# Weights stored as one long run per partition, modulation rows loaded in pairs, and a new order of work

### Which function is being tuned?

```python
mod = c_act @ w_ada + b_ada                          # (B, 6D): shift, scale, gate, twice
h = rmsnorm(x, norm_mix_g) * (1 + sc1) + sh1
x_rnn, y_rnn, u_pool, g_a, g_b = split(h @ w_in)     # D = 1024 columns each
xr = causal_conv(x_rnn, conv_w, conv_b)              # width 4, along the sequence
hr = rg_lru(xr, w_rg_a, w_rg_x, a_param)             # h_t = a_t h_(t-1) + sqrt(1 - a_t^2) i_t x_t
branch_a = (gelu(y_rnn) * hr) @ w_branch_a
branch_b = multiscale_pool(u_pool, w_pool) @ w_branch_b
merged = sigmoid(g_a) * branch_a + sigmoid(g_b) * branch_b
x = x + gt1 * (merged @ w_out)
h = rmsnorm(x, norm_mlp_g) * (1 + sc2) + sh2
x = x + gt2 * (square(relu(h @ w_up)) @ w_down)
out = rmsnorm(x, final_g)
```

### What was edited?

`kernel()` lays each weight out on the host so that what one partition receives is contiguous in DRAM: `runs` turns (8 x 128, n) into (128, 8, n). `w_x` is split into four blocks of 256 columns, each contiguous. The two modulation vectors' rows are interleaved, so that one transfer of 1 MB brings both rows of a block; `ada` becomes 8 tiles of 8 KB a partition in place of 16. The DRAM-to-DRAM casts of the MLP weights go by 16 partitions with 32 KB each, not by 128 partitions with 4 KB. The bytes moved are the same. Besides, the order of the calls is changed on every engine from about the third tile on.

```diff
-    w_in = din("w_in", [D, 5 * D])
-    w_uT = din("w_uT", [D, D])
-    w_ra = din("w_ra", [D, 256])
+    w_xi = din("w_xi", [4, P, 8, 256])
+    w_yi = din("w_yi", [P, 8, D])
+    w_uT = din("w_uT", [P, 8, D])
+    w_ra = din("w_ra", [P, 8, 256])
...
-        ada = [at(f"ada{j}", [P, D], F32, D0 + j * 4 * K1) for j in range(16)]
+        ada = [at(f"ada{j}", [P, 2, D], F32, D0 + j * 8 * K1) for j in range(8)]
...
-        w_x = at("w_x", [P, 8, D], BF16, U0)
+        w_x = at("w_x", [P, 4, 8, 256], BF16, U0)
...
             def load_x(b):
                 if b == 0:
-                    g.wait_ge(q_ada[4], 32)
-                g.dma_start(out=w_x[:, :, b * 256:(b + 1) * 256], in_=w_in[:, b * 256:(b + 1) * 256].rearrange("(k p) n -> p k n", p=P)).then_inc(q_wx[b], 16)
+                    g.wait_ge(q_ada[4], 16)
+                g.dma_start(out=w_x[:, b], in_=w_xi[b]).then_inc(q_wx[b], 16)
...
-                g.dma_start(out=w_gx[:], in_=w_rx.rearrange("(k p) n -> p k n", p=P)).then_inc(s["q_wg"], 16)
+                g.dma_start(out=w_gx[:], in_=w_rx).then_inc(s["q_wg"], 16)
...
-                g.dma_start(out=wuT[:, 4 * h:4 * h + 4, :], in_=w_uT[512 * h:512 * h + 512, :].rearrange("(k p) n -> p k n", p=P)).then_inc(s["q_wuT"], 16)
+                g.dma_start(out=wuT[:, 4 * h:4 * h + 4, :], in_=w_uT[:, 4 * h:4 * h + 4, :]).then_inc(s["q_wuT"], 16)
...
             def cast(k):
                 grp, i = divmod(k, 8)
-                rows = slice(i * P, (i + 1) * P)
+                rows = slice(i * 16, (i + 1) * 16)
...
-                    g.dma_start(out=q_up[u, :, i, :], in_=w_up[rows, u * D:(u + 1) * D]).then_inc(q_cup[u], 16)
+                    g.dma_start(out=q_up[u, rows, :], in_=w_up[u, rows, :]).then_inc(q_cup[u], 16)
...
-            def load_ada(j):
-                src = (1024 + j // 2 * P) if j % 2 == 0 else j // 2 * P
-                e.dma_start(out=ada[j][:], in_=w_adaT[src:src + P, :]).then_inc(q_ada[j // 2], 16)
+            def load_ada(c):
+                e.dma_start(out=ada[c][:], in_=w_ada1[:, c]).then_inc(q_ada[c], 16)
...
             load_ada(0)
+            load_xs(0)
             load_ada(1)
-            load_xs(0)
+            load_xs(1)
             load_ada(2)
+            load_xs(2)
             load_ada(3)
-            load_xs(1)
-            load_ada(4)
-            load_ada(5)
-            load_xs(2)
-            load_ada(6)
-            load_ada(7)
             load_xs(3)
-            for k in range(8, 16):
+            for k in range(4, 8):
                 load_ada(k)
```

Of the new order, a stretch of TensorE's list:

```diff
             u_half(0, 1, 0)
+            gates(6, 0)
             u_half(0, 1, 1)
+            widen()
             u_half(0, 2, 0)
+            gate_b(0, 0)
+            gates(6, 1)
             u_half(0, 2, 1)
             u_half(0, 3, 0)
+            for k in range(0, 3):
+                transpose(4, k)
+            gates(7, 0)
+            for k in range(3, 8):
+                transpose(4, k)
             u_half(0, 3, 1)
-            gate_b(0, 0)
-            transpose(4, 0)
-            gates(5, 1)
-            transpose(4, 1)
-            widen()
-            for k in range(2, 8):
-                transpose(4, k)
+            gates(7, 1)
             for k in range(0, 4):
                 pool_win(0, k)
-            gates(6, 0)
+            project_x(8, 0)
```

```diff
+    def runs(w):
+        return np.ascontiguousarray(np.asarray(w, f32).reshape(-1, P, w.shape[-1]).transpose(1, 0, 2))
...
+        "w_xi": np.stack([runs(w_in0[:, q * 256:(q + 1) * 256]) for q in range(4)]),
+        "w_yi": runs(w_in0[:, D:2 * D]),
...
+        "w_up": np.stack([np.stack([runs(w_up0[:, q * D + h * 512:q * D + h * 512 + 512]) for h in range(2)], axis=1).reshape(P, 8 * D) for q in range(4)]),
+        "w_dn": np.stack([runs(w_dn0[q * D:(q + 1) * D, :]).reshape(P, 8 * D) for q in range(4)]),
+        "w_ada1": np.ascontiguousarray(np.stack([runs(w_adaT[D:2 * D]), runs(w_adaT[0:D])], axis=2)),
+        "w_adaL": np.ascontiguousarray(w_adaT[2 * D:]),
```

More of the change, by code:

```diff
@@ L402, in up @@
                 b = take(("up", m, n))
-                group(b, [(wup[q][:, k, j * P:(j + 1) * P], h2T[m][:, k, :]) for k in range(8)], s["p_up"])
+                group(b, [(wup[q][:, j // 4, k, (j % 4) * P:(j % 4 + 1) * P], h2T[m][:, k, :]) for k in range(8)], s["p_up"])
                 free_when[b] = (s["a_ff"], 32 * m + n + 1)
@@ L487, in tensor @@
             u_half(-1, 0, 0)
-            for k in range(0, 5):
-                transpose(3, k)
+            transpose(3, 0)
+            gates(5, 0)
+            transpose(3, 1)
+            transpose(3, 2)
             project_x(7, 0)
+            transpose(3, 3)
+            transpose(3, 4)
+            gates(5, 1)
             transpose(3, 5)
             transpose(3, 6)
-            gates(5, 0)
             project_x(7, 1)
@@ L531, in tensor @@
                 transpose(5, k)
+            gates(8, 0)
+            transpose(5, 3)
+            transpose(5, 4)
             project_x(9, 0)
-            for k in range(3, 7):
+            for k in range(5, 8):
                 transpose(5, k)
+            branch_b(0, 5)
+            u_half(1, 0, 0)
             project_x(9, 1)
[L536 to L539, removed]
             u_half(1, 0, 1)
@@ L560, in tensor @@
                 pool_win(1, k)
-            project_x(11, 0)
+            gates(9, 0)
             for k in range(3, 7):
                 pool_win(1, k)
+            project_x(10, 0)
+            pool_win(1, 7)
+            gates(9, 1)
+            project_x(10, 1)
+            gate_b(1, 0)
+            branch_b(1, 0)
+            gate_b(1, 1)
+            branch_b(1, 1)
+            gate_b(1, 2)
+            branch_b(1, 2)
+            gates(10, 0)
+            project_x(11, 0)
             project_x(11, 1)
@@ L566, in tensor @@
                 transpose(6, k)
-            gates(10, 0)
+            gates(10, 1)
             for k in range(4, 8):
                 transpose(6, k)
[L570 to L575, removed]
             gate_b(1, 3)
+            branch_b(1, 3)
+            gate_b(1, 4)
+            branch_b(1, 4)
+            gates(11, 0)
             project_x(12, 0)
+            gates(11, 1)
             project_x(12, 1)
[L579 to L582, removed]
             gate_b(1, 5)
+            branch_b(1, 5)
+            gate_b(1, 6)
+            branch_b(1, 6)
+            gate_b(1, 7)
+            branch_b(1, 7)
+            gates(12, 0)
             transpose(7, 0)
             transpose(7, 1)
-            gates(11, 1)
-            transpose(7, 2)
             project_x(13, 0)
+            for k in range(2, 6):
+                transpose(7, k)
             project_x(13, 1)
-            for k in range(3, 7):
-                transpose(7, k)
-            gates(12, 0)
+            transpose(7, 6)
             transpose(7, 7)
-            branch_b(1, 4)
-            gate_b(1, 6)
+            gates(12, 1)
             u_half(2, 0, 0)
@@ L663, in tensor @@
             gate_b(3, 0)
-            gates(17, 1)
             branch_b(2, 7)
+            gate_b(3, 1)
             for k in range(0, 3):
                 pool_win(3, k)
[L668 to L672, removed]
+            gates(18, 1)
+            for k in range(3, 7):
                 pool_win(3, k)
             project_x(20, 0)
+            pool_win(3, 7)
+            gates(19, 0)
+            project_y(16, 0)
             project_x(20, 1)
@@ L838, in tensor @@
             mix_out(1, 2, 0)
+            branch_a(3, 0)
+            gate_a(3, 2)
             mix_out(1, 2, 1)
+            for k in range(0, 8):
+                transpose2(0, k)
+            branch_a(3, 1)
+            gate_a(3, 3)
             branch_a(3, 2)
             gate_a(3, 4)
+            mix_out(1, 3, 0)
             branch_a(3, 3)
             gate_a(3, 5)
-            for k in range(0, 8):
-                transpose2(0, k)
-            mix_out(1, 3, 0)
-            mix_out(1, 3, 1)
             branch_a(3, 4)
             gate_a(3, 6)
+            mix_out(1, 3, 1)
+            mix_out(2, 0, 0)
             branch_a(3, 5)
@@ L1144, in scalar @@
             evict_u(-1, 0, 0)
-            for k in range(0, 4):
+            for k in range(0, 3):
                 evict_hT(3, k)
             tanh_gate(5, 0)
+            evict_hT(3, 3)
+            tanh_gate(5, 1)
+            evict_x(7, 0)
+            decay(5)
+            evict_x(7, 1)
             square_x(4, 0)
-            evict_x(7, 0)
-            evict_x(7, 1)
             evict_u(-1, 0, 1)
             square_x(4, 1)
+            squares(4)
             evict_u(0, 0, 0)
+            squares(5)
             evict_u(0, 0, 1)
+            roots(5)
+            tanh_gate(6, 0)
             evict_u(0, 1, 0)
@@ L1184, in scalar @@
             square_x(5, 3)
-            tanh_b(0, 3)
-            decay(6)
-            tanh_b(0, 4)
-            tanh_b(0, 5)
+            for k in range(3, 6):
+                tanh_b(0, k)
             for k in range(0, 4):
```

(287 more changed lines are left out.)

860 lines of the change are left out of this document (385 added, 475 removed).

### What does the profiler show before the change?

How to read it: one execution, slowest core, us unless ns; L and a number is a source line. 1 busy time by engine, 2 the same in 40 slices (tenths; PEclk the granted TensorE clock), 3 DMA queues, 4 the chain that set the end, 5 groups by cost and what they waited for, 6 DMA issues and landing times.

```text
span 1174.2 us, 16376 instructions; the slowest of 8 cores (1164.5 to 1174.2 us)
## 1 busy us (share of the span) xinstructions
PE 1061.2 (90%) x5154; PEld 494.7 (42%) x5256; DVE 643.3 (55%) x916; ACT 643.1 (55%) x954; POOL 212.7 (18%) x291
## 2 busy tenths in 40 slices
PE   0467899999899997898989999999999999999997
PEld 0233344444444443343434445444444444444443
DVE  4577956698978788899977987003101310130022
ACT  3268788887657587768565245640462056107610
POOL 1313312243304444304221111000000000000000
PEclk9978999999999999998999999999999999999999
DMA  9999243158999899959974989802001200110111
GB/s 281 222 187 193 83 161 126 55 114 189 220 193 174 170 171 163 141 136 52 84 111 131 273 272 297 270 36 72 37 1 37 90 18 1 72 54 19 36 46 63
DMA packets 62739, 148.29 MB, mean 126 GB/s; under 512 B 6848, under 2 KB 22592, under 8 KB 61120
## 3 DMA queue, kind: packets, MB, share of 16 engines
q1 hardware_dynamic: 38336, 111.79, 31.6%
q0 software_dynamic: 24320, 35.46, 25.5%
HBM read 157.52 MB, written 41.95 MB: 170 GB/s over the span
## 4 chain that ended last, share of the span: by engine, by line
PE 71%; issue 8%; DVE 7%; ACT 6%; DMA 6%; POOL 2%; SPq 1%; DVEq 0%; ACTq 0%; POOLq 0%
PE ps L226 50%; PE ps L414 19%; DMA xt<-xin 3%; DMA ada<-w_adaT 2%; DVE xr L1821 2%; DMA w_x<-w_in 1%; POOL thi L2612 1%; DVE thi L1854 1%; DVE thi L1844 1%; DVE xr L1831 1%; PE ps L237 1%; DVE xn L1798 1%; ACT xr L951 1%; ACT a L984 1%; ACT thr L964 0%
## 5 line engine op out<-in xcount | busy, mean ns | idle before, releaser
L226 PE MATMUL ps<-h2T,wup 128*128 128x512 bf16 x1003 | 220.7, 379 | 1.1
L414 PE MATMUL ps<-wdn,ff 128*128 128x512 bf16 x1003 | 220.4, 379 | 1.1
L1950 DVE TENSOR_TENSOR ps<-ps,gtb 128x512 f32<-128x512 f32 x32 | 22.4, 700 | 331.6 <-PE ps L414 331.6
L414 PEld LDWEIGHTS ps<-wdn,ff 128*128 128x128 bf16 x1024 | 100.2, 98 | 120.8
L226 PEld LDWEIGHTS ps<-h2T,wup 128*128 128x128 bf16 x1024 | 100.1, 98 | 120.6
L1821 DVE SCALAR_TENSOR_TENSOR xr<-ps,vecs,xr 128x511 f32<-128x511 f32 (+2 forms) x192 | 131.8, 740 | 17.4 <-ACT xr L951 17.2
L1062 ACT ACTIVATE junk<-x1r 128x1024 bf16<-128x1024 f32 x16 | 16.9, 1057 | 206.5 <-DVE x1r L1954 206.5
L1854 DVE TENSOR_TENSOR_SCAN thi<-thr,hst,thi 128x512 f32<-128x512 f32 x64 | 96.3, 1533 | 19.0 <-POOL thi L2612 19.0
L1044 ACT ACTIVATE ps<-ps 128x512 f32<-128x512 f32 x128 | 74.5, 582 | 54.5 <-PE ps L226 54.4
L2575 POOL TENSOR_SCALAR stat<-stat 128x1 f32<-128x1 f32 (+1 forms) x47 | 13.4, 285 | 497.2 <-ACT junk L1062 322.7
L2612 POOL TENSOR_TENSOR thi<-thi,a 128x1024 f32<-128x1024 f32 x32 | 78.6, 2464 | 112.9 <-ACT a L984 111.3
(11 more groups left out here) (142 smaller groups left out, 1469.8 us busy)
## 6 DMA issues: line engine op xcount, KB each, us to landing
wTb<-w_adaT SPq DMA_DIRECT2D x32, 512.0 KB, 9.6
xt<-xin SPq DMA_DIRECT2D x29, 512.0 KB, 5.7
ada<-w_adaT SPq DMA_DIRECT2D x16, 512.0 KB, 17.9
q_up<-w_up POOLq DMA_DIRECT2D x32, 256.0 KB, 13.6
q_dn<-w_dn POOLq DMA_DIRECT2D x32, 256.0 KB, 19.8
x1b<-xin SPq DMA_DIRECT2D x16, 512.0 KB, 8.9
wup<-q_up SPq DMA_DIRECT2D x8, 1024.0 KB, 15.0
q_x<-x1b SPq DMA_DIRECT2D x16, 512.0 KB, 13.2
```

Source lines behind the costliest of these rows:

```text
L226: ins = pe.matmul(ps[b][:, lo:hi], lhsT=l, rhs=r_, start=(i == 0), stop=(i == len(pairs) - 1))
L414: ins = pe.matmul(ps[b][:, :], lhsT=ff[(32 * m + n) % NRING][:, i * P:(i + 1) * P], rhs=wdn[q][:, j, hs], start=(n == 0), stop=(n == 31))
L1950: v.tensor_tensor(out=ps[b][:, :], in0=ps[b][:, :], in1=gtb2[:, hs], op=ALU.mult).then_inc(s["d_o1"], 1)
```

### What were the times without the change?

| | before |
|---|---|
| time, median of 3 runs | 1176.73 us (1173.24 to 1298.09) |
| the profiled execution's own time | 1175.86 us |
| its span on the slowest core | 1174.2 us (cores: 1164.5 to 1174.2) |
| TensorE matmul busy | 1061.2 us, 90% |
| VectorE busy | 643.3 us, 55% |
| ScalarE busy | 643.1 us, 55% |
| GpSimd busy | 212.7 us, 18% |
| DMA | 62739 packets, 148.29 MB |

### What happened to the run time?

Slower: a run takes 0.66% more time than it did.

The changed kernel takes 1183.4 us (median of 5 runs, 1180.7 to 1184.22) against 1175.1 us before: ratio 1.0066, 95% interval 1.0044 to 1.0088. It is slower by 0.7%, where 1156 us was forecast. Executions in which one die ran at a lower clock are left out of all ratios; in one experiment (the new order alone) that leaves two executions and no interval.

A forecast was written before the change was run, and what follows sets the result against it. The prediction took data to bound the kernel before 120 us and TensorE, with small gaps, after it. From 1176.7 us it took off 20 us for the earlier tile of x, giving 1156 us, range 1136 to 1180.

The forecast's parts named there:

- the head is bound by data and that its chain of waits runs through a row tile of x: Before 120 us: data is the limit; waits run through modulation rows until 31.5 us, w_x until 44.5, x until 77.1.
- long runs would bring the software queue's read rate per engine near that of the hardware queue: Software queue: long runs should bring an engine's 14.8 GB/s read near the hardware queue's 18.8 GB/s.
- engine time freed by this brings x sooner: In the head: cheaper weight packets should let the tile of x land 17 to 22 us sooner, a few of these lost.
- the fall from 309 GB/s with modulation rows to 180 GB/s with cast weights: In the head: the rate falls from 309 GB/s to 180 as soon as the cast weight loads run.
- The tile of x that lands at 77 us should land at 55 to 60, on the path: In the head: a gain of 17 to 22 us, less a few as VectorE becomes the limit.
- the 7168 pieces of 512 B would take half their time: Pieces of w_x, gate and pool weights, nearly all in the head: half their time saved, about 25 us of all engines.
- The up and down casts get cheaper too, but TensorE hardly waits for them: nothing to gain: Casts of the up and down weights: cheaper, but no gain in time, since TensorE hardly waits for them.
- Modulation rows in pairs change little: Modulation loads: pairing rows changes little, since all eight blocks must land.
- The new order, taken at zero plus or minus 12 us: Changed order of work: no net effect on the time, plus or minus 12 us.
- gaps of 15 us in the VectorE-heavy middle: Slower case: gate matmuls ahead of VectorE products that come no sooner add 15 us beyond the head's gain, 1192 us.

### Why was the prediction wrong?

The changed kernel took 1183.4 us against 1175.1 us, where 1156 us was forecast. The main cause is the length of the packets on the software queue, which carries the weights. Long weight packets hold back the small transfers of the hardware queue that the engines wait for: row tiles of x in the head, the first 120 us, and in the old order of work late modulation rows too. With the new layouts alone, in the old order, the kernel took 1189.71 us, ratio 1.0120 (1.0103 to 1.0138). With the same layouts and order, but 64 B of padding that cuts every weight's run back to its old length, it took 1172.06 us, ratio 0.9981 (0.9965 to 0.9996). Against the kernel before, measured beside each, that is 13.3 us slower and 2.6 us faster. Both runs are in the old order. In the new order the head's loss goes with the layouts as well: TensorE starts on the second tile of x at 76.9 to 80.0 us over the cores without them, at 83.6 to 86.2 us with them. What the layouts cost there in time is not settled, as the last point says.

Point by point:

- That the head is bound by data and that its chain of waits runs through a row tile of x was right: in the changed kernel TensorE again waits for that tile, only longer, 11.12 us in place of 4.61 us on core 2.
- That long runs would bring the software queue's read rate per engine near that of the hardware queue was right by the packets' own times: 35.46 MB in 3830 us of packet time is 9.3 GB/s stored, 18.5 GB/s read an engine, where 14.8 was measured and 18.8 hoped for.
- The step that failed is the next one: that engine time freed by this brings x sooner. Two things were wrong in it. First, the fall from 309 GB/s with modulation rows to 180 GB/s with cast weights was taken for lost rate, but the weights are counted as bf16 stored, and twice that is read. Counted as read, the kernel before moved (2 x 7.74 + 7.10) MB in the 72 us from 28 to 100 us on core 2, 314 GB/s. From 44 to 70 us, where its weight packets stored 528 B in the mean, it was 295 GB/s, against 346 GB/s while the hardware queue ran alone (4.15 MB from 20 to 32 us). So there was little to free, 15% in that stretch and not the two fifths that 309 and 180 suggest, and the long runs did free it: the changed kernel reads 339 GB/s there, and 336 GB/s from 28 to 100 us, 7% more than before. Second, all that was gained went to the weights, and a quarter of x's share with it: in these 26 us the software queue stored 3.69 MB in place of 2.88, the hardware queue moved 1.44 MB of x in place of 1.92.
- "The tile of x that lands at 77 us should land at 55 to 60, on the path" was the term of about 20 us. It landed at 81.4 us, later and not sooner. With every weight's run cut short again x had 2.10 MB in the same 26 us, and the tile was there before 69.78 us. The two padding runs price this in the old order: with only the late weights cut short the kernel was 8.5 us slower than before, with the head's cut too it was 2.6 us faster, so the head's long runs cost about 11 us.
- The estimate behind it, that the 7168 pieces of 512 B would take half their time, about 25 us of all engines, is fair as a sum: at the 102 ns that a packet of that queue took from 28 to 100 us they are 46 us. But not half was saved: from 44 to 70 us the packet time for each MB stored fell by a third (98.2% of 16 x 26 us over 2.88 MB, 84.7% over 3.69 MB).
- "The up and down casts get cheaper too, but TensorE hardly waits for them: nothing to gain" overlooked that they could cost. Their long packets, with those of the other late weights, let VectorE wait for modulation rows: 9.8 to 19.0 us over the cores with the layouts alone, 2.5 to 5.2 us with the late weights' runs cut short. In time that is about 13.3 - 8.5 = 4.8 us, a rough figure: the two ratios, 1.0120 (1.0103 to 1.0138) and 1.0084 (1.006 to 1.0108), have intervals that just overlap.
- Modulation rows in pairs change little: nothing speaks against it. They are still in the run of 1172.06 us, but were not tried by themselves.
- The new order, taken at zero plus or minus 12 us: with the long runs it gave back 5.0 us (13.3 us slower without it, 8.3 us with it), so without it the forecast would have been further off. Alone it was not settled; two executions took 1180.25 and 1184.78 us, no faster than the kernel before, while single cores ended at 1154 us. The forecast's own way to be slower, gaps of 15 us in the VectorE-heavy middle, has a likeness in the changed kernel, a wait of TensorE of 16.4 us on core 2. But VectorE stood there for a modulation row from DRAM, not for gate matmuls put ahead of its products. In the new order such waits are not shown to come from long packets alone: with the old layouts they were 4.5 to 25.2 us over the cores.

How a long packet delays the other queue is argued, not shown: if an engine takes packets from its queues in turn, a row of x waits behind a weight packet of 437 ns (74.7% of 16 x 72 us over 1969 packets) in the changed kernel and of 102 ns before. The Trainium skill says as much (DMA: Bandwidth & Descriptors, section Queues, rings and completion order): each engine goes round its queues and changes over only at packet boundaries. The changed split and its undoing by padding agree with that rule: from 44 to 70 us 3.69 MB of weights against 2.88 MB, and 2.85 MB with padding. A packet on that page may hold several descriptors; whether the packets that the trace counts are the same thing, no run here shows.

A likely reason was tried first and fell: weights that are issued earlier because w_x lands earlier. Holding them until x had landed left the tile at 79.8 us and made the kernel slower, 1189.79 us.

### What carries over to other kernels?

Before you lengthen the packets of a transfer, ask whether the engines are already nearly full in read bytes, with casts counted at their source size; here they were, and longer packets bought 7% and shifted the engines toward the queue that had them. Keep the packets of bulk loads short while something that an engine waits for is loaded beside them. Whether longer packets for what is waited for would help was not tried. To test whether packet length is the cause, a few bytes of padding after each row cut the runs and leave nearly everything else in place.

### What was not expected of the hardware?

Between 28 and 100 us on core 2, 3281 packets in place of 11316 brought 213 GB/s in place of 207. That is 3% in bytes as the trace counts them, 7% as read, and 15% as read from 44 to 70 us, where the weight packets of before stored 528 B in the mean. The Trainium skill (DMA: Bandwidth & Descriptors, section Why small descriptors are slow) gives a fixed overhead of about 3 cycles a packet beside one cycle per 32 B. By that, a packet of 2 KB would bear 3 on 64 cycles, 5%, and one of 512 B 3 on 16, 19%; both are estimates from the page, taken at the stored size, and the gains measured as read are of that order.

The longest landing of a late modulation row block of 512 KB on core 2 went from 22.0 us to 43.2 us, while the median fell from 10.3 us to 8.9 us. With the layouts in the old order the longest was 31.9 us, with the late weights' runs cut short 17.2 us. Issue to landing, the tile view of the changed kernel:

```profile
DMA to landing us min/median/max: 3.5/8.9/43.2
```

A median of landing times does not show this loss; the longest does.
